# Shift and gate vectors computed as columns, and a convolution in tiles of 342 positions that hold their neighbours

### Which function is being tuned?

```python
shift, scale, gate = adaln_params(c, w_mod[layer], b_mod[layer])   # silu(c) @ w_mod + b_mod, split in 3
shift_c, scale_c, gate_c = adaln_params(c_ctx, w_mod[layer], b_mod[layer])
h_ctx = rms_norm(ctx, norm_g[layer]) * (1.0 + scale_c) + shift_c
qc, kc, vc, ... = split_proj(h_ctx @ w_in[layer])
h = rms_norm(x, norm_g[layer]) * (1.0 + scale[:, None, :]) + shift[:, None, :]
q, k, v, ga, b, cg, hh, gc = split_proj(h @ w_in[layer])
# q, k: per-head rms norm, rotary on latent tokens
attn = jax.nn.silu(ga) * latent_attention(q, k, v, kc, vc)          # 8 query heads, 2 kv heads, 4096 + 256 keys
conv = jax.nn.silu(gc) * (b * short_conv(cg * hh, conv_w[layer]))   # width 3 over positions
y = jnp.concatenate([attn, conv], axis=-1) @ w_out[layer]
x = x + gate[:, None, :] * y
return rms_norm(x, final_norm_g)
```

### What does the change do?

The shift products swap their operands: 128 weight columns are stationary and the two shift columns (latent and context) move, so a pass of 16 products gives 128 entries of the row as a column, for both vectors at once. VectorE multiplies the identity by four such columns (`dshift`), and one fp32 product with a matrix of ones spreads them to a row of 512 on all partitions. The gate does the same in two column passes for each 256 entries, with four spreads; its bias arrives as columns too. The halo columns stand behind the 1024 own positions in one tile `hall`, and the two convolution groups that need neighbours run in 3 tiles of 342 columns. The query weights land in eight parts. Six dummy products stand at some places among the first key and value products. On VectorE the scaling of the context comes ahead of the first bias additions, and the parts of the output projection sit at other attention steps.

```diff
+        hall = at_("own", [128, 16, 1040], BF16, SL[4])
+        own = [hall[:, :, 512 * i:512 * i + 512] for i in range(2)]
...
+        def conv_tiles(g):
+            return [(342 * t, 342) for t in range(3)] if g in (1, 2) else [(512 * t, 512) for t in range(2)]
...
-        FIRST = 2
+        FIRST = 4
...
-            y_at[8 * NP + 5 + k] = (k // 32, k // 8 % 4, k % 8)
+            y_at[8 * NP + 3 + k] = (k // 32, k // 8 % 4, k % 8)
...
+            def idle(n):
+                for _ in range(n):
+                    e.matmul(bank(5), ones_bf[:], own[0][:, 0, :], start=True, stop=True)
...
-            def bias(b, row, w, *event):
-                acc16(bank(b), lambda kc: sh_bf[:, kc, row:row + 1].broadcast_to([128, 128]),
-                      lambda kc: w[:, kc, :]).then_inc(pe_bias.up(*event))
+            def columns(b, g0, w, *event):
+                for c in range(4):
+                    r = acc16(shift_out(b)[:, g0 + c, :], lambda kc: w[:, kc, c * 128:c * 128 + 128],
+                              lambda kc: sh_bf[:, kc, :])
+                r.then_inc(pe_bias.up(*event))
+            def spread(b, i, *event):
+                e.wait_ge(*vec_bias("diag", i))
+                if i == 0:
+                    e.wait_ge(*act_h("h", 31))
+                e.matmul(bank(b), ones_f[:], dshift[i][:].rearrange("p b d -> p (b d)"), start=True,
+                         stop=True).then_inc(pe_bias.up(*event))
...
                 mod(j)
                 if j == 0:
                     e.wait_ge(*d_wkv())
+                if j >= 4:
+                    idle(6)
                 e.wait_ge(*vec_xg(0, 2 * j + 1))
                 for n in range(4):
                     own_part(n, 2 * j, 2 * j + 2)
+                if 4 <= j < 7:
+                    idle(6)
             for i0 in (0, 4):
-                for k in range(2):
-                    e.wait_ge(*d_wq[i0 // 2 + k]())
+                for k in range(4):
+                    e.wait_ge(*d_wq[i0 + k]())
...
-                        q_part(i, 8 * k, 8 * k + 8)
+                        q_part(i, 4 * k, 4 * k + 4)
...
-            e.wait_ge(*vec_bias("shift"))
-            e.wait_ge(*vec_sum("diag", "x", 1))
-            bias(7, 0, wkv, "kv")
-            bias(6, 0, wq[0], "q", 0)
-            e.wait_ge(*act_h("h", 31))
-            bias(0, 0, wq[1], "q", 1)
+                if n == 14:
+                    e.wait_ge(*vec_bias("shift"))
+                    columns(6, 0, wkv, "ck")
+                    e.wait_ge(*vec_sum("diag", "x", 1))
+                    columns(7, 0, wq[0], "cq", 0)
+            spread(0, 0, "kv")
+            columns(7, 4, wq[1], "cq", 1)
             e.wait_ge(*d_ctx())
             gram(xctx, range(2), 1, "c")
-            e.wait_ge(*vec_bias("v"))
-            bias(7, 1, wkv, "c")
+            spread(6, 1, "c")
+            e.wait_ge(*vec_bias("diag", 3))
+            spread(7, 2, "q", 0)
...
+                if s == 2:
+                    e.wait_ge(*vec_sum("diag", "c"))
+                    spread(1, 3, "q", 1)
...
-                acc16(bank(7, 256), lambda kc: s_bf[:, kc, 0:1].broadcast_to([128, 128]),
-                      lambda kc: wgt[:, kc, :]).then_inc(pe_gate.up(j))
+                for c in range(2):
+                    r = acc16(gate_out()[:, c, :], lambda kc: wgt[:, kc, c * 128:c * 128 + 128],
+                              lambda kc: s_bf[:, kc, :])
+                r.then_inc(pe_gate.up(j))
+            def gate_spread(c):
+                e.wait_ge(*vec_gate("diag", c))
+                e.matmul(bank(7), ones_f[:], gate_row(c), start=True, stop=True).then_inc(pe_gate.up("row", c))
...
                 for g in groups(i):
-                    for tt in range(2):
-                        b = bank(use % 7)
+                    for t, (c0, n) in enumerate(conv_tiles(g)):
+                        b = conv_bank(i, g, t)
                         e.wait_ge(*freed(use - 7))
                         use += 1
                         for kc in range(KC):
-                            r = e.matmul(b, w[:, kc, g, :], hT[tt][:, kc, :], start=kc == 0, stop=kc == KC - 1)
-                            if g in (1, 2) and tt == 1:
-                                o = 0 if g == 1 else 2
-                                rh = e.matmul(bh[:, o:o + 2], w[:, kc, g, :], hH[:, kc, :], start=kc == 0,
-                                              stop=kc == KC - 1)
+                            r = e.matmul(b[:, 0:n], w[:, kc, g, :], hall[:, kc, c0:c0 + n], start=kc == 0,
+                                         stop=kc == KC - 1)
...
+                    if i in (2, 4, 6) and g == 2:
+                        gate_spread(i // 2 - 1)
...
-            k_add(0)
-            token_sums(1, 0, 2, rs_c[:], ("c",), vec_sum("x", 1))
+            e.wait_ge(*pe_gram("c"))
             for kc in range(16):
                 ts(xctx[:, kc, :], xctx[:, kc, :], gm[:, kc, 1:2], ALU.mult).then_inc(vec_cx.up(kc))
+            token_sums(1, 0, 2, rs_c[:], ("c",), vec_sum("x", 1))
+            e.wait_ge(*pe_bias("kv"))
+            e.tensor_copy(out=bias_k[:], in_=bank(0, 256)).then_inc(vec_bias.up("k"))
+            e.tensor_copy(out=bias_v[:], in_=heads(bank(0)[:, 256:512])).then_inc(vec_bias.up("v"))
+            k_add(0)
...
-            for i in range(4):
-                ks = slice(8 * (i % 2), 8 * (i % 2) + 8)
-                e.dma_start(out=wq[i // 2][:, ks, :], in_=k3(w_in[i // 2], 512)[:, ks, :]).then_inc(d_wq[i].up(), 16)
+            for i in range(8):
+                ks = slice(4 * (i % 4), 4 * (i % 4) + 4)
+                e.dma_start(out=wq[i // 4][:, ks, :], in_=k3(w_in[i // 4], 512)[:, ks, :]).then_inc(d_wq[i].up(), 16)
```

More of the change, by code:

```diff
@@ L104, in emit @@
         xh = cst[:, 490:522].rearrange("p (k n) -> p k n", n=2)
+        bgate_sb = cst[:, 522:538]
         bias_k = fixed("bias_k", [128, 256])
@@ L114, in emit @@
         gm = fixed("gm", [128, 16, 2])
+        gcol = fixed("gcol", [128, 16])
         eps_sb = fixed("eps_sb", [128, 1])
@@ L127, in emit @@
         slot0 = (cur[0] + 63) // 64 * 64
-        SL = [slot0 + 16384 * i for i in range(9)]
+        SL = [slot0 + 16384 * i + (512 if i > 5 else 0) for i in range(9)]
         work0 = SL[8] + 16384
@@ L156, in emit @@
         diag = [at_(f"diag{i}", [128, 4, 128], F32, v0 + 9280 + 2048 * i) for i in range(2)]
+        dshift = [at_(f"dshift{i}", [128, 4, 128], F32, kt0 + 8192 + 2048 * i) for i in range(4)]
         t2k = at_("t2k", [128, 2, 4, 128], F32, SL[6])
@@ L211, in emit @@
         d_wm = [flag(f"d_wm{i}", 16) for i in range(7)]
-        d_wq = [flag(f"d_wq{i}", 16) for i in range(4)]
+        d_wq = [flag(f"d_wq{i}", 16) for i in range(8)]
         d_xa = [flag(f"d_xa{i}", 16) for i in range(2)]
@@ L295, in put_bank, with shift_out, gate_out, gate_row @@
             return ORDER.index(o) % 2
+        def shift_out(b):
+            return bank(b, 16).rearrange("p (c r) -> p c r", r=2)
+        def gate_out():
+            return bank(7, 4).rearrange("p (c r) -> p c r", r=2)
+        def gate_row(c):
+            return gate_bc[:, c * 512:c * 512 + 512]
         def gram_bank(t):
@@ L314, in freed, with conv_bank @@
                 return act_ga("silu", n)
[L315 to L323, removed]
+            i, k = divmod(n - 16, 10)
+            if k < 3:
+                return act_cg("cg", i, k) if k < 2 else act_cg("halo", i)
+            if k < 6:
+                return vec_cv("u", i, k - 3) if k < 5 else vec_cv("uh", i)
+            g, tt = groups(i)[k // 2 - 1], k % 2
+            return act_gc("silu", i, tt) if g == 3 else vec_cv("b", i, tt)
+        def conv_tiles(g):
+            return [(342 * t, 342) for t in range(3)] if g in (1, 2) else [(512 * t, 512) for t in range(2)]
+        def conv_bank(i, g, t):
+            k = t if g == 1 else 3 + t if g == 2 else 2 * groups(i).index(g) + 2 + t
+            return bank((16 + 10 * i + k) % 7)
         iters = [(tt, g * 4 + q) for tt in range(2) for g in range(2) for q in range(4)]
@@ L337, in emit @@
         for i in range(8 * NP):
-            while n < len(fill) and n < (i - FIRST) * 128 // (132 - FIRST):
+            while n < len(fill) and n < (i - FIRST) * 128 // (135 - FIRST):
                 early_at.setdefault(i, []).append(fill[n])
@@ L558, in gate @@
                 e.wait_ge(*d_wgt(j))
-                e.wait_ge(*(vec_gate(j - 1) if j else act_qt(7)))
-                acc16(bank(7, 256), lambda kc: s_bf[:, kc, 0:1].broadcast_to([128, 128]),
-                      lambda kc: wgt[:, kc, :]).then_inc(pe_gate.up(j))
+                if j == 0:
+                    e.wait_ge(*act_qt(7))
+                else:
+                    e.wait_ge(*(vec_gate(j - 1) if j % 2 else vec_gate("row", j // 2 - 1)))
+                for c in range(2):
[5 more added lines that the diff above has]
+                e.matmul(bank(7), ones_f[:], gate_row(c), start=True, stop=True).then_inc(pe_gate.up("row", c))
             use = 16
@@ L613, in pv @@
```

(63 more changed lines are left out.)

60 lines of the change are left out of this document (24 added, 36 removed).

### What did one profiled run look like?

The page is one execution under the profiler, slowest core; times in us unless marked ns, Lnnn a source line. Parts: engine busy times, 40 slices in busy tenths (PEclk is TensorE's granted clock), DMA queues, the critical chain, the costliest instruction groups (busy, mean ns, idle before and its releaser), DMA issues.

```text
span 989.3 us, 18048 instructions; the slowest of 8 cores (986.0 to 989.3 us)
## 1 busy us (share of the span) xinstructions
PE 917.3 (93%) x7032; PEld 516.8 (52%) x7032; DVE 369.0 (37%) x619; ACT 476.0 (48%) x647; POOL 50.4 (5%) x66
## 2 busy tenths in 40 slices
PE   2278999999999999999999999999999999999995
PEld 2133454555554444554444445666666666666652
DVE  0110234536898795202222134335511113122246
ACT  1001226344767531010000103899999878788853
POOL 2020000000000000111101111000000000000000
PEclk9567999999999999999999999899999999999998
DMA  9999999993788539965668754942221802020135
GB/s 139 164 171 171 162 166 172 156 171 96 139 140 146 120 48 181 170 113 95 95 99 129 114 95 67 178 112 57 61 57 32 215 2 86 2 85 28 61 85 170
DMA packets 25729, 112.56 MB, mean 114 GB/s; under 512 B 1968, under 2 KB 10160, under 8 KB 17968
## 3 DMA queue, kind: packets, MB, share of 16 engines
q0 software_dynamic: 15456, 78.65, 50.1%
q1 hardware_dynamic: 10192, 32.78, 12.0%
HBM read 177.48 MB, written 12.58 MB: 192 GB/s over the span
## 4 chain that ended last, share of the span: by engine, by line
PE 77%; DMA 9%; DVE 6%; ACT 5%; issue 3%; POOL 0%; DVEq 0%; ACTq 0%; POOLq 0%
PE PS L580 23%; PE PS L614 11%; PE PS L600 11%; PE PS L630 10%; PE PS L364 10%; DMA wm<-w_mod 9%; PE PS L392 5%; ACT PT L914 3%; PE PS L416 3%; PE PS L384 2%; DVE kraw L947 1%; DVE ssh L956 1%; ACT kraw L745 1%; DVE qraw L947 1%; DVE t2k L947 1%
## 5 line engine op out<-in xcount | busy, mean ns | idle before, releaser
L914 ACT ACTIVATE PT<-PS,smx 128x1024 bf16<-128x1024 f32 x272 | 298.7, 1114 | 45.0 <-PE PS L600 44.4
L580 PE MATMUL PS<-own,wcv 128*128 128x512 bf16 x1024 | 229.0, 378 | 0.0
L614 PEld LDWEIGHTS PS<-V,PT 128*128 128x128 bf16 x2176 | 145.9, 98 | 63.4 <-issue 8.1
L614 PE MATMUL PS<-V,PT 128*128 128x130 bf16 x2176 | 167.7, 221 | 1.0 <-ACT PT L914 0.4
L600 PE MATMUL PS<-qT,KT 128*128 128x512 bf16 x544 | 163.5, 383 | 2.5 <-ACT PT L914 2.0
L580 PEld LDWEIGHTS PS<-own,wcv 128*128 128x128 bf16 x1024 | 98.4, 97 | 117.4
L630 PE MATMUL PS<-wo,mixC 128*128 128x512 bf16 x256 | 87.6, 383 | 0.2
L416 PE MATMUL PS<-wkv,xa 128*128 128x512 bf16 x384 | 85.2, 379 | 0.0
L600 PEld LDWEIGHTS PS<-qT,KT 128*128 128x128 bf16 x544 | 50.1, 98 | 45.8 <-issue 11.2
L630 PE MATMUL PS<-wo,mixA 128*128 128x512 bf16 x256 | 66.4, 380 | 0.7 <-DVE mixA L947 0.7
L416 PEld LDWEIGHTS PS<-wkv,xa 128*128 128x128 bf16 x384 | 36.8, 98 | 42.0
(11 more groups left out here) (155 smaller groups left out, 882.5 us busy)
## 6 DMA issues: line engine op xcount, KB each, us to landing
wm<-w_mod POOLq DMA_DIRECT2D x16, 1024.0 KB, 29.8
wcv<-w_conv POOLq DMA_DIRECT2D x8, 2048.0 KB, 16.9
xa<-xT POOLq DMA_DIRECT2D x6, 2048.0 KB, 20.3
wgt<-w_gate POOLq DMA_DIRECT2D x8, 1024.0 KB, 20.4
wo<-w_out POOLq DMA_DIRECT2D x4, 2048.0 KB, 17.3
out<-xo SPq DMA_DIRECT2D x16, 512.0 KB, 3.9
own<-xq POOLq DMA_DIRECT2D x4, 1024.0 KB, 34.2
wq<-w_in POOLq DMA_DIRECT2D x4, 1024.0 KB, 37.2
```

The source lines that it names most:

```text
L580: r = e.matmul(b, w[:, kc, g, :], hT[tt][:, kc, :], start=kc == 0, stop=kc == KC - 1)
L614: r = e.matmul(o_bank(j)[:, q % 2, :], PT[i % 4][:, c * 512 + q * 128:c * 512 + q * 128 + 128], V[:, ch, g, :], start=ch == 0 and q % 2 == ...
L914: e.activation(out=PT[i % 4][:], in_=bank2(i % 2 * 2), func=AF.Exp, scale=SM_SCALE, bias=smx[:, 2:3]).then_inc(act_exp.up(i))
```

### How long did it take before?

| quantity | value |
|---|---|
| median time | 990.78 us (990.24 to 993.79, 3 runs) |
| the profiled execution's own time | 991.04 us |
| its span, slowest core | 989.3 us (cores 986.0 to 989.3) |
| mean granted TensorE clock, cores | 0.963 to 0.971 |
| TensorE busy | 917.3 us (93%) |
| VectorE busy | 369.0 us (37%) |
| ScalarE busy | 476.0 us (48%) |
| GpSimd busy | 50.4 us (5%) |

### What was predicted before the run?

The prediction took TensorE, busy for 917.3 of 989.3 us, to bound the kernel almost everywhere. Its terms, -5.3 - 4.3 - 3.5 + 1 - 0.3 = -12.4 us, gave 978.5 us, between 973 and 986.5.

### Did it help?

Change in run time: -1.2%.

The changed kernel takes 980.19 us (979.79 us the lowest) against 991.08 us before. The ratio to the kernel before is 0.9879, with a 95% interval of 0.9838 to 0.992: 12 us gained, give or take 4; between the two medians it is 10.9 us. Executions in which one die ran at a lower clock than the other are left out of all ratios here. The profiled execution took 980.59 us, with a span of 979.1 us on its slowest core.

What follows compares the result with a forecast made beforehand.

Steps and rivals of the forecast that it cites:

- The tiles of 342 columns: Convolution, two groups with halo products: three tiles of 342 columns save 0.33 us, 16 times, about 5.3 us.
- The gate as columns: Gate passes: eight narrow passes give 7.8 us back, four fp32 spreads take 3.4 us; 4.3 us net saved.
- The shift as columns: Shift passes: twelve narrow passes and four spreads replace four wide ones, 5.7 us less; 3.5 us taken after VectorE's added work.
- The dummies at the start: Start, paced by w_mod's load: six dummies cost about 2.6 us, partly hidden, perhaps bringing full clock earlier; 1 us lost.
- The finer query weights: Query weight loading at the start: changes nothing, since TensorE didn't wait for these weights.
- The end of attention: End of attention moves by two steps: worth at most 0.5 us, entered in the sum as 0.3 us saved.
- The strongest way to a slower end: Clock stays half through dummies (+5 us); TensorE waits for keys and queries, losing gains there and in convolution: 993 us; slower 0.03.

### Why was the prediction right, and where it missed?

The main cause of the measured outcome is TensorE work taken out of the convolution, which is bound by TensorE alone. That stage went from 240.4 to 230.9 us, 9.5 us of a span that is 11.75 us shorter on the median core. With the shift passes wide again and the dummy products taken out, what is left of the change (the convolution, the attention stage and the finer query weights) took 0.989 of the time of the kernel before (0.9868 to 0.9911), where the whole change takes 0.9879 (0.9838 to 0.992). The higher mean clock of the changed kernel is not the cause: that kernel had 0.969 to 0.975 of full speed on its cores, the changed one 0.973 to 0.981.

- **The tiles of 342 columns: 5.3 us forecast.** Right. The two groups with neighbours took 13.96 us in place of 14.60 us, eight times, which is 5.1 us. Undoing them alone made the convolution 5.7 us longer. A product of 342 columns takes 0.1454 us in a run, and 0.145 us had been forecast from 0.216 us for 512. The Trainium skill, page "TensorE: Matmul & The Clock Gate", section "Back-to-back issue gap", gives columns / 2.4 + 2.5 ns for the isolated gap at full clock; by that, 145.0 ns (an estimate), and the trace agrees. For a long stream in which each product loads weights the same section gives about 131 ns at 512 columns; here such a stream takes 216 ns, and the measurement decides.
- **The gate as columns: 4.3 us net forecast.** Right. Undoing it alone made the convolution 4.0 us longer (the last gate pass, 0.97 us shorter now, and the fourth spread, 0.86 us more, lie behind it). A pass of 32 narrow products takes 0.78 us, 24.4 ns each, where 16 products of 256 columns took 1.75 us. The same page of the Trainium skill, section "Wait — 56ns, not 53.3ns?", has a floor of about 25 ns from start to start however few the columns; the starts within a pass are 25.2 ns apart here, which agrees.
- **The shift as columns: 3.5 us forecast.** This step failed. It took 5.7 us of TensorE's products at the full clock, less 2.2 us for waits on VectorE. But the attention gate starts 105.85 us behind the last modulation pass, and it was 105.9 us before: nothing was gained. With the shift passes alone made wide again the kernel took 0.9871 of the time of before (0.9847 to 0.9894), no more than the 0.9879 of the whole change. The loss to VectorE was sized well: the one core that kept its clock gained 3.3 us (102.6 against 105.9 us). It starts the context 5.4 us earlier and gives 2.1 us back behind that, to a spread that stands there now (0.86 us) and to longer waits for VectorE's scaled weights and rotated keys. What the step left out is the clock. Behind 128 narrow products (two columns each) in a run it fell to 1.2 GHz on seven of eight cores, for 3.4 us on five of them and 6.8 us on two, and the key and value block behind them took 5.16 us on one of these, where the core that kept its clock needed 3.40 us. The seven cores gained 1.6 us at most and lost 0.4 us at worst. With 64 of the narrow products moved behind that block, four cores kept the clock, and all four reached the gate after 102.6 to 102.8 us. The Trainium skill, on the same page, section "What's actually happening", says that the clock gate follows how busy TensorE has been; here PE counts as busy throughout the narrow run, and yet the clock falls behind it.
- **The dummies at the start: 1 us of loss forecast.** Wrong in sign at the spot, and small in the end. The six dummy products raised the clock ahead of the last two key and value blocks that run among the modulation passes (1.89 instead of 3.57 us for eight products), and query work starts 1.3 us earlier. The last modulation pass then comes 0.9 us later relative to it. TensorE waits longer for the input tiles `xa` (2.1 to 3.9 us on the eight cores, 0 to 1.8 us before), on DMA engines that are busy throughout, at 166 GB/s before and 167 GB/s after. Within that wait or right behind it the clock fell to half on five of the eight cores (on none before), and the 64 products behind it took 5.2 to 6.1 us there, where the others needed 3.73 us. Taking the dummies out alone made the first query product 1.65 to 2.15 us later, and the last modulation pass at most 0.9 us later.
- **The finer query weights: nothing forecast, since TensorE didn't wait for them.** In the kernel before it did wait, 0.2 us on three cores and 0.9 us on one, and in the kernel after no longer. They were not undone alone, so their share of the start is not shown; in those waits there was no more than this to win.
- **The end of attention: 0.3 us forecast.** Attention is 1.3 us shorter on the median core, but by 2 to 4 us on the cores of die 0, and within 1.1 us, either way, on those of die 1. In the profiled execution of the kernel before, die 0 had a lower clock in two stretches there, 0.82 from 626 to 642 us and again from 786 to 802 us on core 0, where core 4 on die 1 had 1.00 (after: 1.00 on both dies). At full clock attention took 337.6 to 338.5 us before and 337.2 to 339.2 us after. That the moved steps bring anything was not shown. The products on V, narrowed from 130 to 129 columns, follow each other after 57.1 ns as before and brought nothing.

The total came out near the forecast, 980.19 us against 978.5 us, because the two terms that carry it, 9.6 us together, were right. That the rest came out close as well is luck: the 3.5 us that the shift didn't bring were made up in part by a start that cost nothing and, in the profiled execution, by the attention stage that was shorter because one die of the kernel before had a lower clock. On die 1, whose clock stayed at full in attention in both, the median span went from 987.5 to 976.7 us. The strongest way to a slower end had been put as a clock that stays at half through the dummies and a lead lost in waits. It half happened: the lead was lost, but for the clock in other places, and the convolution's gain could not be lost to it, since TensorE waits there for neither VectorE nor a transfer.

### What carries over to other kernels?

In a stage that only TensorE bounds, count the products and their columns and price them at the pace of a run: 0.216 us for 512, 0.145 us for 342, 0.024 us for a narrow one. Bringing a few border columns into evenly cut tiles, or turning a broadcast vector from the stationary operand into a moving one of two columns, gave here what the sum said: 5.1 us of 5.3 us for the tiles, 4.0 us of 4.3 us for the gate. Where narrow products are to stand in a long run, read the granted clock of the wide ones behind them on every core: the saving can go there, and it won't show in the busy share.

### What did the hardware show that was not expected?

- A run of 128 two-column products of 3.2 us, at 100% PE and LDWEIGHTS busy time, was followed by the clock at half on 7 of 8 cores. The run spared one core here, one in the kernel with the two neighbour columns in a tile of their own, none in the one with the gate as a row, and three in the one without dummies. With 64 and 64 apart, and a spread and 64 more behind, the clock fell on 4 of 8. Passes of 32 between wide products were never followed by a fall in the convolution (PEclk 9 in all those slices). What decides between the cores is open.
- The price of a fall depends on more than its length. Without one the way to the gate took 102.6 to 102.9 us in every kernel with narrow passes, with one 104.0 to 108.1 us; core 1 and core 7 of the changed kernel were both back at full clock after 3.4 us and needed 104.3 and 106.1 us.
- TensorE 0.85 to 2.15 us earlier at the first query product was at most 0.9 us earlier at the last modulation pass. On one chip it was even 1.8 us later there with the dummies than without them and with wide shift passes (203.1 against 201.3 us). Why the landing of the tiles moves by more than the lead was not tried.
- TensorE's wait for `xa` near 175 us was 2.8 to 5.9 us in the four experiments that kept the dummies, and the clock fell within it or right behind it on all eight cores of each. In the changed kernel it fell on five of eight. In the kernel with wide shift passes and no dummies the wait was at most 1.3 us, and no core's clock fell. In the changed kernel three cores waited 2.7 to 3.4 us and kept the clock, and one waited 2.1 us and lost it. What decides is open.
- 129 columns for 130 changed nothing in the pace of the products on V, 57.1 ns from start to start in both kernels over some 1900 steps.
